# Free times of shared buffers in the planner, and the keys' affine step on GpSimd, in a four-layer decoder trunk

## The diff under test

The table WAYS of step lengths gives the affine step j0 to GpSimd (1.45 us) where ScalarE had it (0.8 us), and the code that issues it moves from ScalarE's program to GpSimd's. A planned length "D" (pure delay) is put ahead of GpSimd's part of vh. The hops go from 0.2, 0.13, 0.15 and 0.15 us to 0.1 us each. Two new tables say which engine's part of a step first takes a shared buffer and which frees it: the squares b, the banks px and py, qs, g0 to g2 and Hp. A step's part in the plan then starts no earlier than the buffer's free time. The idle counter's bound grows too. In the diff the first of the last two hunks is in ScalarE's program, the second in GpSimd's. The arithmetic is the same.

```diff
-    "j0": "A.8", "j1": "V1.45|G1.7", "jb": "P.3", "j2": "V1.42|G1.4", "j3": "V1.35",
+    "j0": "G1.45", "j1": "V1.45|G1.7", "jb": "P.3", "j2": "V1.42|G1.4", "j3": "V1.35",
...
-    "cx": "P.33", "vx": "A.26", "cu": "P.2", "vu": "A.26", "ch": "P.26", "vh": "V.59|G.57", "cy": "P.25",
+    "cx": "P.33", "vx": "A.26", "cu": "P.2", "vu": "A.26", "ch": "P.26", "vh": "V.59|D.35 G.57", "cy": "P.25",
...
-HOPS = dict(P=0.2, A=0.13, V=0.15, G=0.15)
+HOPS = dict(P=0.1, A=0.1, V=0.1, G=0.1)
+TICK = 1.0
...
+TAKES = {"nsq": ("A", "b"), "nmm": ("P", "ps"), "k2": ("A", "b0"), "j1": ("V", "b1"), "lora": ("AV", "qs"), "k1": ("AV", "qs"), "r1": ("AV", "qs"),
+         "v1": ("AV", "qs"), "cx": ("P", "px"), "sx2": ("P", "px"), "cy": ("P", "py"), "sx4": ("P", "py"), "vh": ("V", "Hp"), "a1": ("A", "g0"),
+         "a2": ("V", "g2"), "a3": ("A", "g1"), "e0": ("A", "g0"), "e1": ("A", "g1"), "e2": ("A", "g2"), "sx0": ("A", "g0"), "sx5": ("VG", "g1 g2")}
+FREES = {"nmm": ("P", "b"), "ks": ("P", "b0"), "jb": ("P", "b1"), "lora": ("V", "qs"), "kx": ("V", "qs"), "rx": ("V", "qs"), "vx_": ("V", "qs"),
+         "vh": ("VG", "px Hp"), "sx3": ("A", "px"), "e0": ("A", "py"), "nfin": ("V", "ps"), "a4": ("V", "g0 g1 g2"), "e5": ("V", "g0 g1 g2"),
+         "sx4": ("P", "g0"), "sxb": ("P", "g1 g2")}
...
     def step(self, k, since=0.0, small=False, **kw):
+        parts, held = TAKES.get(k, ("", ""))
+        held = max([since] + [self.freed.get(name, 0.0) for name in self.names(held, kw)])
+        if "P" in parts:
+            since = held
...
+                if x == "D":
+                    t += w
+                    continue
+                if x in parts:
+                    t = max(t, held)
...
+        parts, frees = FREES.get(k, ("", ""))
+        for j, name in enumerate(self.names(frees, kw)):
+            self.freed[name] = done[parts[min(j, len(parts) - 1)]]
...
-        elif k_ == "j0":
-            act.wait_ge(("a",) + d, prior(t["m2"]))
-            A(out=M.fm[:, 0:n], in_=M.fa[:, 0:n], func=AF.Identity, scale=M.prm[:, L // 2, PE_KA + pr:PE_KA + pr + 1],
-              bias=M.der[:, L // 2, DV_OMKA + pr:DV_OMKA + pr + 1]).then_inc(*B.on("act_prep", ("km0",) + d))
...
+        elif k_ == "j0":
+            pool.wait_ge(("a",) + d, prior(t["m2"]), ("der",))
+            ts(out=M.fm[:, 0:n], in0=M.fa[:, 0:n], scalar1=M.prm[:, L // 2, PE_KA + pr:PE_KA + pr + 1],
+               scalar2=M.der[:, L // 2, DV_OMKA + pr:DV_OMKA + pr + 1], op0=ALU.mult, op1=ALU.add).then_inc(*B.on("pool_prep", ("km0",) + d))
```

More of the change, by code:

```diff
@@ L356, in __init__ @@
         self.ended = 0.0
+        self.freed = {}
         self.lock = None
@@ L404, in step @@
         kw["at"] = {}
+        done = {}
         for way in WAYS.get(k, ()):
@@ L415, in step @@
                 kw["at"].setdefault(x, start)
+                done[x] = t
             ends.append(t)
@@ L424, in step, with names @@
                 kw["at"][x] = self.floor[x] = end
+        parts, frees = FREES.get(k, ("", ""))
+        for j, name in enumerate(self.names(frees, kw)):
+            self.freed[name] = done[parts[min(j, len(parts) - 1)]]
         kw["t"] = self.ended = t
         return kw
+    def names(self, text, kw):
+        return ["b%d" % (kw["kk"] % 2) if name == "b" else kw["ps"][0] if name == "ps" else name for name in text.split()]
     def fit(self, x, t, w, funcs):
@@ L517, in lay @@
             for x in P.at:
-                P.at[x] += 1.0
+                P.at[x] += TICK
             P.idle += 1
-            assert P.idle < 4000, len(live)
+            assert P.idle < 100000, len(live)
 def until(P, *tests):
@@ L1536, in act_program @@
             A(out=M.fw[:, 0:n], in_=M.fw[:, 0:n], func=AF.Exp, scale=DECAY).then_inc(*B.on("act_prep", ("eX",) + d))
-        elif k_ == "j0":
-            it, q = s["it"], s["q"]
-            L, d, t, pr = it["L"], it["id"] + (q,), it["t"][q], 2 * it["pg"] + q
-            n = TBS[it["tb"]][1]
-            act.wait_ge(("a",) + d, prior(t["m2"]))
-            A(out=M.fm[:, 0:n], in_=M.fa[:, 0:n], func=AF.Identity, scale=M.prm[:, L // 2, PE_KA + pr:PE_KA + pr + 1],
-              bias=M.der[:, L // 2, DV_OMKA + pr:DV_OMKA + pr + 1]).then_inc(*B.on("act_prep", ("km0",) + d))
         elif k_ == "vt":
@@ L2115, in pool_program @@
             e.tensor_copy(out=M.VF[q][:, 0:n], in_=M.fv[:, 0:n]).then_inc(*B.on("pool_prep", ("VF",) + it["id"] + (q,)))
+        elif k_ == "j0":
+            it, q = s["it"], s["q"]
+            L, d, t, pr = it["L"], it["id"] + (q,), it["t"][q], 2 * it["pg"] + q
+            n = TBS[it["tb"]][1]
+            pool.wait_ge(("a",) + d, prior(t["m2"]), ("der",))
+            ts(out=M.fm[:, 0:n], in0=M.fa[:, 0:n], scalar1=M.prm[:, L // 2, PE_KA + pr:PE_KA + pr + 1],
+               scalar2=M.der[:, L // 2, DV_OMKA + pr:DV_OMKA + pr + 1], op0=ALU.mult, op1=ALU.add).then_inc(*B.on("pool_prep", ("km0",) + d))
         elif k_ == "j1":
```

## The program it belongs to

```python
def even_layer(h, conv_hist, shift_prev, wkv_state, w_in, conv_w, shift_mu, w0, w2, a0, a2,
               k_k, k_a, r_k, gn_g, gn_b, w_out):
    proj = h @ w_in
    ...
    y_a = a_b * conv_out * jax.nn.silu(a_z)
    shifted, new_shift = token_shift(shift_in, shift_prev, shift_mu)
    ...
    w_log = (-jax.nn.softplus(-(w0 + jnp.tanh(wl) @ w2)) - 0.5).astype(jnp.float32)
    decay = jnp.exp(-jnp.exp(w_log))
    a = jax.nn.sigmoid(a0 + al @ a2)
    kk = heads(k * k_k)
    kk = kk / jnp.maximum(jnp.sqrt(jnp.sum(kk * kk, axis=-1, keepdims=True)), 1e-12)
    k = k * (1 + (a - 1) * k_a)
    y, new_wkv = wkv7_scan(rh, heads(decay), kh, vh, kk, ah, wkv_state)
    ...
    out = jnp.concatenate([y_a, y_b], axis=-1) @ w_out
```

## Where the time went without the edit

| | before |
|---|---|
| time, median of 3 (lowest to highest) | 2333.54 us (2251.7 to 2393.03) |
| the profiled execution's own time | 2250.02 us |
| its span, slowest of 8 cores | 2249.0 us (others 2237.9 to 2247.0) |
| TensorE busy | 1884.6 us, 84% |
| VectorE busy | 1360.3 us, 60% |
| ScalarE busy | 1249.2 us, 56%, of it 242.5 us table loads (189) |
| GpSimd busy | 367.1 us, 16% |
| granted TensorE clock, mean of the core | 0.923 of full speed |

### Profiler output for the unedited kernel

One profiled execution on the slowest core, in us unless ns is written; L12 is line 12 of the kernel. 1 busy time (PEld: TensorE's weight loads), 2 busy tenths in 40 slices (PEclk: granted clock), 3 DMA queues, 4 the chain that ended last, 5 costly groups with the idle time before them and its releaser, 6 DMA issues.

```text
span 2249.0 us, 63954 instructions; the slowest of 8 cores (2237.9 to 2249.0 us)
## 1 busy us (share of the span) xinstructions
PE 1884.6 (84%) x23311; PEld 1135.2 (50%) x23311; DVE 1360.3 (60%) x2669; ACT 1249.2 (56%) x2591; POOL 367.1 (16%) x474
## 2 busy tenths in 40 slices
PE   3788777888888798899989888788788889889998
PEld 1355555656545554444444555565554465444444
DVE  1565566556666646767556566654655664586666
ACT  3665677645666635552346566664566564566223
POOL 0012222223212200000002222322212221000000
PEclk8999898888998899999999899987898999999999
DMA  8120000110101255441461100110010033444207
GB/s 186 48 39 2 16 3 17 32 39 30 21 2 21 40 167 154 112 103 22 144 155 20 21 2 2 25 38 31 29 30 2 2 58 124 134 130 120 49 17 231
DMA packets 66741, 135.88 MB, mean 60 GB/s; under 512 B 9728, under 2 KB 21248, under 8 KB 62848
## 3 DMA queue, kind: packets, MB, share of 16 engines
q1 hardware_dynamic: 60384, 94.80, 13.3%
q0 software_dynamic: 6048, 36.98, 9.6%
HBM read 126.69 MB, written 42.04 MB: 75 GB/s over the span
## 4 chain that ended last, share of the span: by engine, by line
PE 55%; DVE 15%; ACT 14%; issue 12%; DMA 2%; SPq 1%; DVEq 0%; ACTq 0%; POOL 0%; POOLq 0%
PE p L1136 33%; PE p L1158 3%; DVE hT L1744 3%; ACT L1438 3%; PE p L1395 2%; ACT work L1464 2%; PE p L1230 2%; PE p L1241 2%; PE p L1367 1%; PE py L1158 1%; ACT work L1454 1%; PE p L1249 1%; DVE work L2034 1%; ACT work L1566 1%; PE px L1284 1%
## 5 line engine op out<-in xcount | busy, mean ns | idle before, releaser
L1136 PE MATMUL p<-hT,ws 128*128 128x512 bf16 (+2 forms) x4176 | 815.0, 351 | 68.3 <-DVE hT L1744 22.4
L1136 PEld LDWEIGHTS p<-hT,ws 128*128 128x128 bf16 x4176 | 380.5, 102 | 427.0 <-issue 128.5
L1438 ACT ACT_TABLE_LOAD x189 | 242.5, 1283 | 4.5 <-PEq L2264 1.1
L1475 ACT ACTIVATE work<-work 128x512 bf16<-128x512 f32 (+1 forms) x200 | 106.2, 560 | 131.2 <-DVE work L1753 37.2
L1158 PE MATMUL p<-cb 128*128 128x128 bf16 x1884 | 156.0, 249 | 4.0 <-issue 1.3
L2142 POOL TENSOR_TENSOR Hp<-Hsum,eend 128x128 f32<-128x128 f32 x128 | 64.9, 507 | 535.7 <-DVE Hsum L1875 529.5
L1158 PEld LDWEIGHTS p<-cb 128*128 128x128 bf16 x1884 | 137.9, 113 | 19.3 <-issue 11.3
L1136 PE MATMUL p<-yTa,ws 128*128 128x512 bf16 (+1 forms) x640 | 145.8, 351 | 0.0
L1136 PE MATMUL p<-yTb,ws 128*128 128x512 bf16 (+1 forms) x640 | 145.4, 350 | 0.0
L1454 ACT ACTIVATE work<-p,prm 128x512 f32<-128x512 f32 (+1 forms) x130 | 81.6, 628 | 103.1 <-PE p L1136 66.5
L1557 ACT CAST work<-p 128x512 bf16<-128x512 f32 (+1 forms) x168 | 97.1, 581 | 65.3 <-PE p L1230 64.6
(11 more groups left out here) (192 smaller groups left out, 3614.2 us busy)
## 6 DMA issues: line engine op xcount, KB each, us to landing
xd<-work SPq DMA_DIRECT2D x96, 256.0 KB, 2.3
work<-xd SPq DMA_DIRECT2D x96, 256.0 KB, 6.9
work<-xT SPq DMA_DIRECT2D x64, 256.0 KB, 8.0
ws<-w_even POOLq DMA_DIRECT2D x14, 1024.0 KB, 9.6
ws<-w_odd POOLq DMA_DIRECT2D x14, 1024.0 KB, 10.3
yT<-work SPq DMA_DIRECT2D x32, 256.0 KB, 2.9
ws<-w_even POOLq DMA_DIRECT2D x8, 768.0 KB, 8.9
Hs<-swkv SPq DMA_DIRECT2D x8, 512.0 KB, 3.6
```

The source lines that it names most:

```text
L1136: ins = mm(M.ps[ps[0]][:, cols], lhsT=M.WS[slot[0]][:, w0 + k * 128:w0 + (k + 1) * 128], rhs=src(k, sl), start=k == 0, stop=k == 7)
L1438: e.add_instruction(mybir.InstLoadActFuncSet(name=M.nc.get_next_instruction_name(), engine=mybir.EngineType.Activation, act_func_set_id=fu ...
L1475: A(out=M.b[k % 2][:, 0:n], in_=M.xb[tb % 2][:, k, 0:n], func=AF.Square).then_inc(*B.on("act_norm", ("sq",) + s["b"]))
```

## Expected

The prediction took TensorE to set the pace in the even layers (busy 84%, 55% of the chain). It took 5 us for the move and 19 us for the order, together 24 us, off 2250 us: about 2228 us, range 2180 to 2280 us.

## Measured

Change in run time: -1.4%.

| | before | after |
|---|---|---|
| time, median of 4 (lowest to highest) | 2292.62 us (2248.15 to 2393.03) | 2250.26 us (2214.58 to 2303.27) |
| ratio to before, 95% interval | | 0.986 (0.982 to 0.990) |
| the profiled execution's own time | 2250.02 us | 2214.58 us |
| its span | 2249.0 us | 2213.5 us |

In some executions the cores of one die ran at a lower clock; the medians hold such executions and the ratios leave them out, so the ratio is the figure to read. The change made the kernel 1.4% faster, and the profiled span fell by 35.5 us. The median of before was measured again beside after, and with one execution more it stands lower than in the table ahead of the prediction.

A forecast was written before the change was run, and what follows sets the result against it.

The forecast's parts named there:

- The term for the move: Even layers: 33 us of affine steps leave ScalarE, which holds 14% of the chain, so about 5 us come back.
- The term for the order: TensorE's waits for X, hT and U, 64 us together: the new order saves three tenths, 19 us.
- The way to the other side: GpSimd's join of keys starts late behind Hp's decay, plus ten table loads: about 2303 us; slower by over 2%, chance 0.13.

## Looking back

### Why the prediction was partly right

**What made it faster.** The measured gain of 1.4% (0.986, 0.982 to 0.990) comes from the order in which the planner now lays the steps. With the step moved to GpSimd and the order kept, the kernel took 0.998 of the time before; with the step left on ScalarE and the new order it took 0.985. In the profiled execution TensorE's idle time was 20.9 us less and its filler matmuls (which compute nothing and are laid by the planner to keep the clock up) took 14.1 us less, at 3070 in place of 3047. With 0.5 us of the other matmuls that is the 35.5 us of the span, and 32.9 of them lie in the third layer alone. With the same order and the step on ScalarE, idle time was 27.7 us less than before and filler 9.4 us less, so the shorter idle time is the part that repeats.

**And why that order is good.** It behaves as a good draw among several, and no run shows it to be the work of the free times. With the planner's hops at 0.09 us instead of 0.10 the kernel took 1.002 of the time before, with 0.11 it took 0.997, and with the hops of before each 0.01 us longer 1.014. In each between 409 and 551 of TensorE's 2118 planned steps changed place, and nothing else was edited. The free times by themselves, with their delay, cost 2.0%, and with the old hops and the step on GpSimd 0.2%. The new hops alone gave 0.994. New hops and free times with the step planned and run on ScalarE gave 0.987: 524 steps stand elsewhere, the gain lies in the first layer (13.9 us) as well as in the third (18.1 us), and it is as large. So good orders are not as rare as a single lucky one, but the four drawn with short hops and free times lie at 0.986, 0.987, 0.997 and 1.002, 0.993 in the mean, and the one with short hops alone is at 0.994. The four drawn with hops of 0.13 to 0.21 us lie from 1.000 to 1.020. That speaks for the shorter hops and not for the free times, but so few draws don't settle it.

**The size and the base.** The prediction said 2228 us, 22 us under the profiled 2250 us, which is 1.0% (its terms summed to 24 us, which would be 2226 us), and gave a change within 2% its largest chance, 0.63, which is what came. The profiled time came to 2214.58 us, 35 us less, and the median of all executions to 2250.26 us. The first step that failed was the base. The forecast was counted down from the profiled execution alone, while the median that stood in the table was 2333.54 us; held against that, 2228 us is a gain of 4.5%, three times what was measured. A relative gain of 1.0% should have been stated as such. Even against the profiled execution the sum was small: 35 us came where it had 24.

**The term for the move, 5 us.** Its size held in the old order: 0.16%, about 4 us, with an interval that reaches zero. In the new order the move brought nothing (0.985 with the step on ScalarE, 0.986 on GpSimd). It was reckoned as the 14% of the chain that ScalarE holds, of 33 us; the size fits that, and no run shows that this is the reason. The 33 us took the median of 0.81 us for all 40 steps, where eight of them are of about 0.5 us: the sum is 30 us, and ScalarE's busy time fell by 26.4 us when the step alone was moved. On GpSimd the steps took 37.3 us, where the prediction allowed up to 54. It didn't see that the new order adds 18 table loads of 1.28 us, 23.1 us, to ScalarE, so that its busy time fell by 5.6 us only.

**The term for the order, 19 us.** This step failed in its mechanism. It was taken as three tenths of the waits of TensorE for X, for hT and for U, 64 us. Those waits came to 66.3 us after the change, 2.7 us more (X 22.5 to 29.7, hT 22.4 to 21.3, U 18.7 to 15.3), and to 54.2 us in the kernel with hops of 0.09 us, which gained nothing. They make up 64 of 364 us of idle time. The gain came from TensorE's other waits, some 280 of them, which fell from 284.8 to 259.7 us in sum, and from filler, which no wait shows because an engine that runs filler is busy. The fraction of three tenths had nothing behind it, and that the term has the right sign and some two thirds of the size (the order gained 28.4 us in the profiled execution with the step on ScalarE) is chance.

**The way to the other side.** It was that GpSimd, which takes its steps in a fixed order, would come to the affine step late, behind the decays of the state Hp, and that ten more table loads would come on top, for 2303 us. The first didn't come: VectorE's wait for the step fell from 11.2 to 7.2 us, GpSimd's own product of the join waited 4.8 us instead of 33.5, and with the move alone the kernel was no slower (0.998). Of table loads eighteen came, and the kernel was faster all the same. The way in which the kernel could really have been slower was not named: another draw of the order, such as the 1.020 that the free times gave with the old hops and the step on ScalarE.

### What to carry to other kernels

Where a program lays out the order of instructions from modelled times, a change to the model redraws the order, and the result of one draw says little of the model: draw two or three neighbours by shifting a constant by a hundredth before crediting the change. Separate the two effects that such a change mixes by crossed kernels, the new code in the old order and the old code in the new order. Read filler work beside idle time, since an engine kept busy on purpose hides its waiting, and read its count beside its time: here the one rose by 23 while the other fell by 14.1 us.

### What was not expected of the hardware

An order that differs only by a redraw moves this kernel by up to 1.6 per cent (0.986 against 1.002), and the granted clock moves with it: in the 75 us of the third layer where the draws part, the core's clock was 0.99 with TensorE busy for 66.5 us after the change, 0.91 with 63.8 with hops of 0.09 us, and 0.89 with 61.3 before. The first is the upper of the clock's two levels (2.4 GHz) nearly throughout, the others hold stretches at the lower one (1.2 GHz): in 15 us of the kernel before (1717.4 to 1732.4 us) the clock was 0.66, with TensorE busy for 10.2 us. The projections' matmuls of 512 columns in the 75 us took 379 ns in the mean at 0.99, 404 at 0.91 and 418 at 0.89. So more idle time and longer matmuls come together here; which of them brought the other, these rows don't show. The Trainium skill describes such a swing between the clock gate's two levels in a kernel that idles between groups of matmuls (TensorE: Matmul & The Clock Gate, A second HAM failure mode); these three rows agree in direction, as the clock is lower where TensorE is idle for longer.

For 128x512 elements the affine step with one input took 1052 ns on GpSimd and 814 ns on ScalarE, while a product of two inputs took 1651 ns on GpSimd and 861 ns on VectorE. The Trainium skill holds GpSimd to be about half as fast as VectorE for elementwise work with two inputs and roughly at line rate with one (GPSIMD Engine Reference, Engine selection). The rows of two inputs agree, with a factor of 1.9. Those of one input agree only in part: a GpSimd step with one constant took 1533 ns where the next one, with two constants, took 614 ns; no run here separates why.

What stays open: whether free times with short hops give better orders on the average. Nine draws show only that the spread is as large as the gain. The hops of 0.1 us with the step planned on GpSimd and without free times were not tried, nor were the free times without the planned delay ahead of GpSimd's decay of Hp.
